# Recurrent mixer: factors of the next round made inside the levels of the inverse

**Profile.** One profiled execution on the slowest core, in us unless ns is written; L12 is line 12 of the kernel. 1 busy time (PEld: TensorE's weight loads), 2 busy tenths in 40 slices (PEclk: granted clock), 3 DMA queues, 4 the chain that ended last, 5 costly groups with the idle time before them and its releaser, 6 DMA issues.

```text
span 2382.3 us, 33138 instructions
## 1 busy us (share of the span) xinstructions
PE 2200.0 (92%) x13296; PEld 1985.7 (83%) x13296; DVE 1113.3 (47%) x1769; ACT 844.2 (35%) x1378; POOL 146.2 (6%) x150
## 2 busy tenths in 40 slices
PE   5999998898888998999989999898988889999997
PEld 3999997755777898999979999895567778899997
DVE  2343344565555445344453433537555554444444
ACT  3332334333224235333343333443422333343333
POOL 1000002001220000000000000300022200100001
PEclk7999999969998999999999999999799999999999
DMA  6554562311001343543235445622100023423422
GB/s 245 212 191 189 212 254 97 116 59 54 4 1 53 129 154 128 216 168 132 100 131 213 175 176 201 230 99 82 55 1 3 1 106 124 151 97 103 153 102 76
DMA packets 43957, 297.35 MB, mean 125 GB/s; under 512 B 4865, under 2 KB 6209, under 8 KB 14529
## 3 DMA queue, kind: packets, MB, share of 16 engines
q1 hardware_dynamic: 42336, 294.83, 33.3%
q10 hardware_dynamic: 1504, 0.95, 0.1%
HBM read 293.24 MB, written 2.52 MB: 124 GB/s over the span
## 4 chain that ended last, share of the span: by engine, by line
PE 84%; DVE 9%; ACT 2%; issue 2%; DVEq 1%; DMA 0%; ACTq 0%; POOLq 0%; SPq 0%
PE ps L409 21%; PE ps L410 21%; PE ps L411 21%; PE ps L712 3%; PE ps L838 3%; PE ps L452 3%; PE ps L776 2%; PE ps L643 2%; DVE w_lo L1129 1%; PE ps L612 1%; PE ps L718 1%; PE ps L461 1%; PE ps L695 1%; ACT w_hi L902 1%; PE ps L625 1%
## 5 line engine op out<-in xcount | busy, mean ns | idle before, releaser
L1129 DVE TENSOR_TENSOR w_lo<-ring,w_hi 128x1024 fp32r<-128x1024 f32 (+3 forms) x408 | 454.9, 1117 | 867.3 <-ACT w_hi L902 867.0
L902 ACT ACTIVATE w_hi<-ring 128x1024 fp32r<-128x1024 f32 (+3 forms) x408 | 395.1, 970 | 804.9 <-PE ps L411 631.3
L409 PE MATMUL ps<-hA_hi,w_hi 128*128 128x384 f32 x1776 | 612.5, 345 | 55.2 <-DVE hA_lo L1115 46.7
L410 PE MATMUL ps<-hA_lo,w_hi 128*128 128x384 f32 x1776 | 603.3, 340 | 0.0
L411 PE MATMUL ps<-hA_hi,w_lo 128*128 128x384 f32 x1776 | 603.1, 340 | 0.0
L409 PEld LDWEIGHTS ps<-hA_hi,w_hi 128*128 128x128 f32 x1776 | 339.2, 191 | 84.8 <-issue 74.2
L410 PEld LDWEIGHTS ps<-hA_lo,w_hi 128*128 128x128 f32 x1776 | 339.4, 191 | 0.3
L411 PEld LDWEIGHTS ps<-hA_hi,w_lo 128*128 128x128 f32 x1776 | 338.9, 191 | 0.0
L409 PE MATMUL ps<-hid_hi,w_hi 128*128 128x384 f32 x704 | 237.0, 337 | 0.0
L410 PE MATMUL ps<-hid_lo,w_hi 128*128 128x384 f32 x704 | 236.6, 336 | 0.0
L411 PE MATMUL ps<-hid_hi,w_lo 128*128 128x384 f32 x704 | 236.6, 336 | 0.0
(11 more groups left out here) (235 smaller groups left out, 2513.0 us busy)
## 6 DMA issues: line engine op xcount, KB each, us to landing
ring<-wstream SPq DMA_DIRECT2D x224, 1024.0 KB, 4.8
ring<-wstream SPq DMA_DIRECT2D x64, 704.0 KB, 4.2
small<-small_d SPq DMA_DIRECT2D x2, 3976.0 KB, 14.1
const<-const_d SPq DMA_DIRECT2D x1, 2056.0 KB, 9.1
x<-x_d SPq DMA_DIRECT2D x1, 1536.0 KB, 14.6
out_y<-x SPq DMA_DIRECT2D x1, 1536.0 KB, 5.1
const<-const_d SPq DMA_DIRECT2D x1, 387.0 KB, 3.4
out_k<-big ACTq DMA_DIRECT2D x2, 128.0 KB, 2.2
```

The source lines that it names most:

```text
L409: mm(out, stat_[0], mov[0], start=start, stop=False)
L410: mm(out, stat_[0], mov[1], start=False, stop=False)
L902: A(w_hi[:, m % 2, 0:c1 - c0], ring[:, slot, c0:c1], ACT.Copy).then_inc(hi_ready.sem, 1)
L1129: v.tensor_tensor(w_lo[:, m % 2, 0:c1 - c0], ring[:, slot, c0:c1], w_hi[:, m % 2, 0:c1 - c0], ALU.subtract).then_inc(split_ready.sem, 1)
```

**Starting point.**

| what | before |
|---|---|
| median of 3 executions (lowest, highest) | 2377.31 us (2377.27, 2384.89) |
| the profiled execution, its span | 2384.12 us, 2382.3 us |
| PE (TensorE matmul) busy | 2200.0 us, 92% of the span |
| DVE (VectorE) busy | 1113.3 us, 47% |
| ACT (ScalarE) busy | 844.2 us, 35% |
| POOL (GpSimd) busy | 146.2 us, 6% |
| chain that ended last | PE 84%, DVE 9%, ACT 2%, issue 2% |
| mean granted TensorE clock | 0.953 of full speed |

**Reference program.**

```python
def step(S, inp):
    r_t, w_t, k_t, v_t, kk_t, a_t = inp
    sa = jnp.einsum('bhvk,bhk->bhv', S, kk_t)
    S = (S * w_t[:, :, None, :] - sa[..., None] * (kk_t * a_t)[:, :, None, :]
         + v_t[..., None] * k_t[:, :, None, :])
    return S, jnp.einsum('bhvk,bhk->bhv', S, r_t)

s_fin, y = lax.scan(step, s0, xs, reverse=reverse)
```

**Patch.** The running sums of the next round are issued in level 3 in place of level 6, into banks 4 and 5. To leave these free, the second product of a level goes to bank 2 or 3, where the first one was. ScalarE makes the exponentials of d=0 after level 3 and those of d=1 after level 4. VectorE makes the factors in four parts: the key factors of d=0 after the second addition of level 4, the value factors of d=0 between the two additions of level 5, the key factors of d=1 after the second addition of level 5, and the value factors of d=1 between the two additions of level 6.

```diff
-                        if m == LEVELS - 1 and rd < 2:
+                        if m == 3 and rd < 2:
                             running_sums(rd + 1)
...
-                                    last = mm(ps[:, 4 + grp, q * P:(q + 1) * P], Tt[:, u, :], X[:, u, :],
+                                    last = mm(ps[:, 2 + grp, q * P:(q + 1) * P], Tt[:, u, :], X[:, u, :],
...
-                def decays(rd):
+                def decays(rd, ds):
                     act.wait_ge(cum_ready.sem, cum_ready.at(layer, rd + 1))
-                    for d in range(2):
+                    for d in ds:
...
-                    if rd < 2:
-                        decays(rd + 1)
+                        if rd < 2 and m in (3, 4):
+                            decays(rd + 1, (m - 3,))
...
+                def key_factors(rd, d):
+                    dve.wait_ge(exps_ready.sem, exps_ready.at(layer, 2 * rd + d + 1))
+                    c0, c1 = ROUNDS[rd][d] * P, (ROUNDS[rd][d] + 1) * P
+                    for hh in range(2):
+                        o, e = 64 * hh, 64 * hh + 64
+                        for z, src in enumerate((kk, r)):
+                            v.tensor_tensor(KR[o:e, 2 * d:2 * d + 2, hh, z, :], src[o:e, :, c0:c1],
+                                            E1[o:e, d, :, 1 - z, :], ALU.mult)
+
+                def value_factors(rd, d):
+                    c0, c1 = ROUNDS[rd][d] * P, (ROUNDS[rd][d] + 1) * P
+                    v.tensor_copy(pend[:, rd % 2, d, :], E1[:, d, :, 0, P - 1 if d == 0 else 0])
+                    v.tensor_tensor(KB[:, d, :, 0, :], kd[:, d, :, c0:c1], E2[:, d], ALU.mult)
+                    last = v.tensor_tensor(KB[:, d, :, 1, :], b[:, d, :, c0:c1], E2[:, d], ALU.mult)
+                    if d == 1:
+                        last.then_inc(factors_ready.sem, 1)
...
-                                v.tensor_tensor(T[:, sl, :], T[:, sl, :], pv(4 + grp), ALU.add
+                                v.tensor_tensor(T[:, sl, :], T[:, sl, :], pv(2 + grp), ALU.add
                                                 ).then_inc(t_ready.sem, 1)
...
+                            if rd < 2 and (m, grp) in ((4, 1), (5, 1)):
+                                key_factors(rd + 1, m - 4)
+                            if rd < 2 and (m, grp) in ((5, 0), (6, 0)):
+                                value_factors(rd + 1, m - 5)
...
-                    if rd < 2:
-
-                        factors(rd + 1)
```

More of the change, by code:

```diff
@@ L296, in hybrid_step @@
             Signal(n, NJ) for n in ("scored", "maxed", "exped", "normed", "pT_psum", "pT_ready", "o_psum", "o_done"))
-        cum_ready, exps_ready, factors_ready = (Signal(n, 3) for n in ("cum_ready", "exps_ready", "factors_ready"))
+        cum_ready, factors_ready = (Signal(n, 3) for n in ("cum_ready", "factors_ready"))
+        exps_ready = Signal("exps_ready", 6)
         gram_psum, gram_masked = Signal("gram_psum", 24), Signal("gram_masked", 24)
@@ L1026, in decays @@
                         first = 0 if d == 0 else P - 1
-                        last = A(pmid[:, 2 * d:2 * d + 2], cs[:, :, 1, first], ACT.Exp, scale=DECAY)
-                    last.then_inc(exps_ready.sem, 1)
-                decays(0)
+                        A(pmid[:, 2 * d:2 * d + 2], cs[:, :, 1, first], ACT.Exp, scale=DECAY
+                          ).then_inc(exps_ready.sem, 1)
+                decays(0, (0, 1))
                 for rd in range(3):
@@ L1355, in _ @@
                     v.memset(KR[o:o + 64, :, hh].rearrange("p a b c -> p a (b c)"), 0.0)
-                factors(0)
+                for d in range(2):
+                    key_factors(0, d)
+                    value_factors(0, d)
                 v.memset(s_in[:, :, :], 0.0).then_inc(state_ready.sem, 1)
@@ L1550, in _ @@
                                 if rd == 0:
-                                    pool.wait_ge(exps_ready.sem, exps_ready.at(layer, 1))
+                                    pool.wait_ge(exps_ready.sem, exps_ready.at(layer, 2))
                             if m >= 2:
```

**Forecast.** The prediction took TensorE to bound the levels of the inverse and VectorE to bound between rounds. Four boundaries at 2.5 us plus 0.7 us in the second layer gave 2377.3 - 10.7 = 2366.6 us, range 2360 to 2374.

**After the run.** The kernel now needs 0.55% less time.

The kernel after the change took 2368.49 us (median of seven executions, 2362.59 to 2372.09). The kernel before, in seven executions beside it, took 2378.91 us (2376.89 to 2384.92). By the medians that is 10.4 us less. The ratio, which goes by the means (2367.33 against 2380.49 us), is 0.9945, with a 95% interval of 0.9928 to 0.9962: 13.2 us less, with 9.0 to 17.1 us inside the interval.

The account below looks back on a forecast made before the run.

Parts of the forecast that it names:

- Not 4.6 but 3.0 us, because then the wait for TensorE's last product remains: End of a round: with the factors gone, the state update can start near 616.5 instead of 619.5, 3.0 us earlier.
- The value factors between the two additions of the last level cost about 0.5 us: Last level: second-half value factors (0.9 us) delay the second addition, so products for U end about 0.5 us later.
- The running sums only move, at no cost: Running sums (1.73 us) only move from level 6 to level 3, on a TensorE that is full in both.
- The other factors fall where VectorE waits: In the levels: the remaining factors fall where VectorE waits for TensorE, so they should cost nothing.
- The bank of the second product brings no new wait: In the levels: the copy of the first product is waited for anyway, so the bank adds no wait.
- 2.5 us a boundary, four boundaries, 10 us: Boundaries between rounds: a net gain of 2.5 us at each of four, 10 us in all.
- 0.7 us more, from Gram products in the second layer that took 6.59 us: Second layer: eight Gram products on the chain, started 2.5 us earlier, leave VectorE as limit, gaining about 0.7 us.
- The strongest way to slower: TensorE idles before the masks, its clock falls, and one level after each boundary takes twice 4.66 us: After each boundary: +18.6 us in all, ending near 2385 us; slower by over 0.5% was given chance 0.04.

**Why the prediction was right, and where its terms were off.**

The main cause of the measured gain (10.4 us by the medians, 13.2 by the means) is the one that was forecast: the fourteen factor operations of VectorE, 4.6 us on the chain, left the end of the round. With these operations alone put back there, and everything else of the change kept, the kernel took 2377.94 us, a ratio of 0.9995 to the kernel before; and the stretch from the last level's second product to the first mask went from 9.07 us back to 11.86 us. More weight (0.60) had lain on a change within 0.5% than on a faster one (0.36); the ratio of 0.9945 lies just past that line, with an interval (0.9928 to 0.9962) that reaches to both sides of it.

- "Not 4.6 but 3.0 us, because then the wait for TensorE's last product remains": right. VectorE's state update now starts behind TensorE's last product into the output and not behind the factors. With the value factors of the second half made a level earlier, so that nothing of them stands in the last level, the stretch was 8.80 us against 11.68 before: 2.9 us.
- "The value factors between the two additions of the last level cost about 0.5 us": right in kind, too large. Making them a level earlier saved 0.27 us at each boundary. The step that failed is that the delay of VectorE's second addition was passed on whole. The second addition would have had to wait for its own half of the product in any case (it then started 1.07 us behind the first, against 1.34), and TensorE works on the first half of the products for U meanwhile: it waited 0.21 us.
- "The running sums only move, at no cost": nearly. On the chain, sums and the product behind them in level 3 take 1.93 and 1.78 us after; before, the sums in level 6 took 1.73, and the products at both places 1.78 and 1.98. With 1.96 for the last level's product without sums ahead of it (measured with the factors put back at the end), that is 5.67 against 5.49 us: 0.2 us a round. The rounds with the factors at the end and the sums in the levels were also 0.2 us longer than before (53.89 against 53.70, 54.75 against 54.57).
- "The other factors fall where VectorE waits": right, with little to spare. At the end of level 4 they left it 0.46 us idle ahead of the next addition; in level 5 they made the second addition 0.27 us late (1.34 us behind the first, 1.07 before), which cost nothing, as a level still took 4.66 us.
- "The bank of the second product brings no new wait": right. With the bank alone changed, a level took 4.66 us and the kernel 2380.32 us, a ratio of 1.0011 (0.9992 to 1.0030).
- "2.5 us a boundary, four boundaries, 10 us": the first mask came 2.6 us earlier behind the last level's product (11.68 against 9.07), 10.4 us for four. The two errors, 0.5 us where 0.27 was lost and nothing where 0.2 was, nearly cancel; that is luck.
- "0.7 us more, from Gram products in the second layer that took 6.59 us": this term should not have been in the sum. First, the row was misread: eight records are four products, half the set, at about half speed (0.82 us a record; at full clock a set of sixteen records takes 7.13 us, pauses included). Second, all that the runs show speaks for that execution's clock and not for the kernel. In the two traces that round got 4.31 us shorter and not 2.65, about 2 us of it on those Gram products (before, from the last level's second product to the last masks' turn it was 21.94 us there, 1781.10 to 1803.04, against 19.95 in the first layer, 610.73 to 630.68). But with only the bank changed, and the factors still at the end, these products were not on the chain there at all, and the round took 53.72 us and not 55.42; nor were they with the factors put back at the end of the changed kernel. The measured time cannot tell a forecast of 10.0 us from one of 10.7.
- "The strongest way to slower: TensorE idles before the masks, its clock falls, and one level after each boundary takes twice 4.66 us": the idling did not grow, and no level took twice its time. TensorE's pause for the last masks was 3.45 or 3.46 us at both boundaries of the first layer, before and after, and behind it the granted clock was low in both kernels: 0.66 at both boundaries of the first layer before, 0.66 and 0.51 after. Only the second of these cost time: from the first mask to the first products with the state it took 14.48 us against 13.23, 1.25 us lost, once and not four times.
- A rival that the forecast did not name is that the gain comes from TensorE's clock, with the pause of 3.06 us ahead of the Gram products gone. Filling that pause with matmuls, without moving a factor, gave 2378.80 us, a ratio of 1.0005 (0.9985 to 1.0026), and the mean granted clock was 0.957 before the change (25 executions) and 0.957 after it (seven).

The two profiled executions lie 15.6 us apart and their rounds only 11.2. The rest lies in parts of the program that are the same, some of it at a different granted clock, and it is less than the 5.2 us by which the profiled execution before lay above its kernel's median. That it is only the spread of executions is likely but not shown; no run here tells whether the change has a part in it.

**What to carry to other kernels.**

An operation that one engine makes at the end of a round, while the other waits, can be put into the idle time of an earlier stage; what is gained is not its duration but the time to whatever ends last then, here 2.9 of 4.6 us, less what the moved work delays where it lands. In a stage in which two engines alternate, it is safest behind the last operation that the other engine waits for. Between two of them it is free only where the other engine has work for longer than the delay: the value factors made the second addition 0.27 us late in level 5 and in the last level alike, but only in the last level, with 1.00 us of products left to do, did TensorE wait. A chain of one execution contains that execution's clock: before a slow stretch of it enters a sum, see whether it comes back in the same stretch of the other layer or the next round.

**What the runs showed of the hardware.**

A key factor operation that takes 0.41 us took 1.30 us in level 4 after the change, while GpSimd made its mask there, and 1.30 or 1.31 us at the other three boundaries. The timeline of the kernel after:

```profile
601.58 2.32 POOL L1563 TENSOR_TENSOR big<-big,const 128x512 f32<-128x512 f32 x2 [2.52 <-DVE big L1390]
...
602.87 1.30 DVE L1344 TENSOR_TENSOR small<-r,small 64x256 f32<-64x256 f32 x1
...
604.19 0.42 DVE L1344 TENSOR_TENSOR small<-kk,small 64x256 f32<-64x256 f32 x1
...
605.41 0.69 DVE L1390 TENSOR_TENSOR big<-big,ps 128x512 f32<-128x512 f32 x1 [0.46 <-PE ps L777]
...
606.75 0.68 DVE L1390 TENSOR_TENSOR big<-big,ps 128x512 f32<-128x512 f32 x1
```

The operation ends 0.3 us after GpSimd's two masks do (604.17 against 603.90), and the next one, with GpSimd idle, takes 0.42 us again. (The last line is the second addition of level 5, behind the value factors.) The Trainium skill, "SBUF — State Buffer", section "Summary: rules for kernel authors", says that when a VectorE instruction has two inputs in SBUF and a GpSimd instruction reads SBUF, the second one to issue is blocked until the first finishes; this trace agrees, with 0.9 us added. It cost nothing here, because 0.46 us of idle time was left.

The executions of one and the same kernel lay up to 24.7 us apart (25 of the kernel before, 2367.62 to 2392.35 us), more than twice what the change gave. Medians of seven and more, and the lengths of single stretches in the traces, could tell it; one time could not.
